# Keys and values in paired halves, tokens transposed on chip, halo tiles two by two, and two probability transposes moved

**Profiler page.** How to read it: one execution, slowest core, us unless ns; L and a number is a source line. 1 busy time by engine, 2 the same in 40 slices (tenths; PEclk the granted TensorE clock), 3 DMA queues, 4 the chain that set the end, 5 groups by cost and what they waited for, 6 DMA issues and landing times.

```text
span 253.7 us, 3127 instructions; the slowest of 8 cores (252.2 to 253.7 us)
## 1 busy us (share of the span) xinstructions
PE 242.8 (96%) x1158; PEld 188.6 (74%) x1158; DVE 209.4 (83%) x194; ACT 183.6 (72%) x200; POOL 11.8 (5%) x28
## 2 busy tenths in 40 slices
PE   7999999999899998999999999999999999999990
PEld 6766768775578766788888877888888888887870
DVE  4592689575999999998899988999999969469773
ACT  4737499759897979559976675997967775295912
POOL 0403120220000000000000000000000000000000
PEclk9999999999999999999999999999999999999997
DMA  6999999999999999999999999999999999996002
GB/s 146 309 343 330 336 348 336 340 332 348 326 328 340 331 346 333 366 324 295 332 324 358 327 348 344 331 350 332 348 338 353 335 322 338 340 357 218 5 0 83
DMA packets 12974, 77.59 MB, mean 306 GB/s; under 512 B 1440, under 2 KB 1696, under 8 KB 4256
## 3 DMA queue, kind: packets, MB, share of 16 engines
q1 hardware_dynamic: 12672, 77.07, 90.9%
q10 hardware_dynamic: 288, 0.34, 0.5%
HBM read 76.87 MB, written 0.52 MB: 305 GB/s over the span
## 4 chain that ended last, share of the span: by engine, by line
PE 72%; DVE 17%; issue 5%; ACT 2%; DMA 2%; SPq 0%; DVEq 0%; ACTq 0%
PE proj_ps L380 36%; PE sum_ps L400 11%; PE wide_ps L380 10%; DVE w_lo L951 10%; PE wide_ps L400 4%; PE sum_ps L380 4%; PE turn_ps L438 3%; DMA h_f<-in_xt_own 2%; DVE row_max L1038 1%; DVE scores L1036 1%; ACT w_hi L700 1%; PE sum_ps L541 1%; PE turn_ps L460 1%; DVE h_f L1071 1%; PE sum_ps L460 1%
## 5 line engine op out<-in xcount | busy, mean ns | idle before, releaser
L951 DVE TENSOR_TENSOR w_lo<-w_raw,w_hi 128x2048 fp32r<-128x2048 f32 (+2 forms) x82 | 162.2, 2018 | 21.9 <-ACT w_hi L700 9.4
L700 ACT ACTIVATE w_hi<-w_raw 128x2048 fp32r<-128x2048 f32 (+1 forms) x80 | 133.9, 1720 | 11.9 <-DMA w_raw<-in_w_stream 6.3
L380 PE MATMUL proj_ps<-w_hi,a_hi 128*128 128x512 f32 x160 | 45.1, 404 | 0.0
L380 PE MATMUL proj_ps<-w_hi,a_lo 128*128 128x512 f32 x160 | 43.1, 391 | 0.0
L380 PE MATMUL proj_ps<-w_lo,a_hi 128*128 128x512 f32 x160 | 43.1, 391 | 0.0
L380 PEld LDWEIGHTS proj_ps<-w_hi,a_hi 128*128 128x128 f32 x160 | 28.5, 188 | 8.9 <-issue 3.2
L380 PEld LDWEIGHTS proj_ps<-w_lo,a_hi 128*128 128x128 f32 x160 | 29.9, 188 | 6.9 <-DVE w_lo L951 0.5
L380 PEld LDWEIGHTS proj_ps<-w_hi,a_lo 128*128 128x128 f32 x160 | 30.0, 188 | 6.8 <-DVE a_lo L963 0.2
L400 PE MATMUL sum_ps<-w_hi,b_hi 128*128 128x512 f32 x44 | 17.2, 391 | 0.0
L400 PE MATMUL sum_ps<-w_hi,b_lo 128*128 128x512 f32 x44 | 17.1, 389 | 0.0
L400 PE MATMUL sum_ps<-w_lo,b_hi 128*128 128x512 f32 x44 | 12.3, 389 | 0.0
(11 more groups left out here) (159 smaller groups left out, 265.1 us busy)
## 6 DMA issues: line engine op xcount, KB each, us to landing
w_raw<-in_w_stream SPq DMA_DIRECT2D x68, 1024.0 KB, 16.8
w_raw<-in_w_stream SPq DMA_DIRECT2D x12, 256.0 KB, 7.9
h_f<-in_xt_own SPq DMA_DIRECT2D x2, 256.0 KB, 4.3
hp_f<-in_xt_prev SPq DMA_DIRECT2D x2, 256.0 KB, 8.1
x<-in_x_own SPq DMA_DIRECT2D x1, 512.0 KB, 25.0
u_t<-in_g_final SPq DMA_DIRECT2D x1, 512.0 KB, 11.8
out_tokens<-x SPq DMA_DIRECT2D x1, 256.0 KB, 2.8
out_tokens<-x ACTq DMA_DIRECT2D x1, 256.0 KB, 3.2
```

The lines of the kernel that those rows point to most:

```text
L380: last = nc.tensor.matmul(out, st[:, k, :], weights[meets_low][:, cols(k)], start=(k == 0 and j == 0), stop=(k == KT - 1 and j == len(pass ...
L700: nc.scalar.activation(w_hi[i % HI_SLOTS][:, part], w_raw[i % RAW_SLOTS][:, part], ACT.Copy).then_inc(w_hi_ready, step)
L951: V.tensor_tensor(lo, raw, hi.bitcast(F32), ALU.subtract).then_inc(w_lo_ready, end - first)
```

**Starting point.**

| what | value |
|---|---|
| measured time, median of 3 | 255.57 us (255.1 to 255.81) |
| profiled execution: its time, span of the slowest core | 255.45 us, 253.7 us |
| granted TensorE clock, 8 cores | 0.993 to 0.999 |
| TensorE matmul busy | 242.8 us (96%), 1158 instructions |
| VectorE busy | 209.4 us (83%) |
| ScalarE busy | 183.6 us (72%) |
| queue of the loads | 77.07 MB, 90.9% of 16 engines' span |
| DMA rate, 40 slices | 146 and 309 GB/s in the first two, then 295 to 366, until slice 36 |
| ScalarE's `w_hi` copies: idle before them, waiting for the loads | 6.3 us |
| chain that ended last | PE 72%, DVE 17%, issue 5%, ACT 2%, DMA 2% |

**Computes.**

```python
h = rms_norm(x, g_mix)
cb, cc, cx, q, k, v, gate_c, gate_a = split(h @ w_in)
conv_out = (cb * causal_conv3(cc * cx, conv_w)) @ w_conv_out      # 3 taps: needs the 2 tokens before
attn = sliding_window_attention(rotary(q), rotary(k), v, sinks)   # window 128: own and previous block
attn_out = attn @ w_attn_out
x = x + (sigmoid(gate_c) * conv_out + sigmoid(gate_a) * attn_out) @ w_o
h = rms_norm(x, g_ffn)
x = x + (silu(h @ w_gate) * (h @ w_up)) @ w_down
return rms_norm(x, g_final)
```

**Patch.** For keys and values each eighth of the weights now meets the own and the previous tokens in turn, so the previous tokens are loaded and split earlier. The load of `x` (512 KB) goes; TensorE transposes the loaded `h_f` instead, half of it after warm-up matmul 17 and half inside keys and values, and ScalarE copies it to `x`. There are 20 warm-up matmuls for 34. A halo half is eight matmuls of 256 columns for four of 512: the column groups now hold two feature tiles for each of the two column halves, `halo_c` is 256 wide, and `turn_halo` transposes two blocks with one matmul against a wider `halo_pick`. `turn_probs(0)` and `turn_probs(3)` stand half a chunk later on TensorE, with their copies and masks moved on ScalarE and VectorE.

```diff
-WARM_UP = 34
+WARM_UP = 20
...
             load_turned(h_f, xt_own_d, 0, xt_loaded)
             load_weights(0, (0,))
+            load_turned(hp_f, xt_prev_d, 0, xt_prev_loaded)
+            load_weights(0, range(1, 4))
             load_turned(h_f, xt_own_d, 1, xt_loaded)
-            load_weights(0, range(1, 7))
-            load_turned(hp_f, xt_prev_d, 0, xt_prev_loaded)
-            load_weights(0, (7,))
             load_turned(hp_f, xt_prev_d, 1, xt_prev_loaded)
+            load_weights(0, range(4, 8))
...
-                if i == AT["gc0"]:
-                    sp.dma_start(x[:], x_own_d).then_inc(x_loaded, 16)
...
+            def turn_tokens(half):
+                pe.wait_ge(xt_loaded[half], 16)
+                pe.wait_ge(first_table_loaded, 16)
+                turn(f"x_{half}", [h_f[:, 4 * half + j, :] for j in range(4)])
+
+            for n in range(WARM_UP):
+                nc.tensor.matmul(sum_ps[:, 0:N], w_hi[2][:, 0:P], w_hi[2][:, 0:N], start=True, stop=True)
+                if n == 16:
+                    turn_tokens(0)
...
-                for j in range(4):
-                    rows = slice(HALO_COLS * j, HALO_COLS * (j + 1))
-                    k = 4 * half + j
-                    last = nc.tensor.matmul(halo_out[HALO_OF.index(name)][rows, :], halo[:, k, :],
-                                            w_raw[i % RAW_SLOTS][:, cols(k)], start=(half == 0), stop=(half == 1))
+                for step in range(2):
+                    for j in range(4):
+                        rows = slice(HALO_COLS * j, HALO_COLS * (j + 1))
+                        k, col = 4 * half + 2 * (j // 2) + step, j % 2 * 2 * P
+                        last = nc.tensor.matmul(halo_out[HALO_OF.index(name)][rows, 0:2 * P], halo[:, k, :],
+                                                w_raw[i % RAW_SLOTS][:, k * N + col:k * N + col + 2 * P],
+                                                start=(half == 0 and step == 0), stop=(half == 1 and step == 1))
...
-            k8("kv", [(kv_ps[1], OWN, ()), (kv_ps[0], PREV, ())], ready=("h0", "prev0"), steps=KT)
+                for k in range(KT):
+                    half = k // 4
+                    new = k % 4 == 0
+                    pe.wait_ge(w_hi_ready, k + 1)
+                    both(k, a_hi, b_hi, hi, ...)
+                    both(k, a_lo, b_lo, hi, ...)
+                    pe.wait_ge(w_lo_ready, k + 1)
+                    last = both(k, a_hi, b_hi, lo)
+                    if k == KT // 2 - 1:
+                        turn_tokens(1)
...
-                    for j in range(4):
-                        last = nc.tensor.matmul(halo_ps[:, w * 4 + j, :], halo_c[:, w, j * P:(j + 1) * P], halo_pick,
-                                                start=True, stop=True)
+                    for j in range(2):
+                        last = nc.tensor.matmul(halo_ps[:, w * 4 + 2 * j:w * 4 + 2 * j + 2, :],
+                                                halo_c[:, w, j * P:(j + 1) * P], halo_pick, start=True, stop=True)
...
-            own_k8("cx1", between=lambda: turn_probs(0, (q_t_ready, 1)))
+            own_k8("cx1")
             score(2)
+            turn_probs(0, (q_t_ready, 1))
             turn_u(0, (q_t_ready, 2))
...
-            own_k8("gc0", between=lambda: turn_probs(3, (pt_all_ready, 3)))
+            own_k8("gc0")
             weigh_values(2)
+            turn_probs(3, (pt_all_ready, 3))
...
+            for half in range(2):
+                act.wait_ge(turned, TURN[f"x_{half}"])
+                copy(x[:, cols(half)], turn_ps[half][:].rearrange("p k t -> p (k t)"), x_ready)
...
-                copy(halo_c[:, which % 2, :], halo_out[which], halo_read, rstd_halo[:])
+                copy(halo_c[:, which % 2, :], halo_out[which][:, 0:2 * P], halo_read, rstd_halo[:])
...
             gain_first(h_g, h_f, 0, xt_loaded)
             low_h(0)
             split_low(0, 0, 1)
+            gain_first(hp_g, hp_f, 0, xt_prev_loaded)
+            low_prev(0)
+            for part in range(1, 4):
+                split_low(0, part, part + 1)
             gain_first(h_g, h_f, 1, xt_loaded)
...
```

More of the change, by code:

```diff
@@ L70 @@
 AHEAD = HI_SLOTS
-WARM_UP = 34
-TURNS = ["k", "q0", "q1", "p0", "u0", "p1", "p2", "u1", "p3", "cb0",
+WARM_UP = 20
+TURNS = ["x_0", "x_1", "k", "q0", "q1", "p0", "u0", "p1", "p2", "u1", "p3", "cb0",
          "cb1", "merged0", "merged1", "x2_0", "x2_1"] + [f"act{p}" for p in range(PAIRS)]
 TURN = {name: i + 1 for i, name in enumerate(TURNS)}
-SPLITS = ["h0", "h1", "prev0", "prev1", "y0", "y1", "attn0", "attn1", "merged0", "merged1", "h2_0", "h2_1"]
+SPLITS = ["h0", "prev0", "h1", "prev1", "y0", "y1", "attn0", "attn1", "merged0", "merged1", "h2_0", "h2_1"]
 SPLITS += [f"act{p}" for p in range(PAIRS)]
@@ L85 @@
 FIRST_TABLE = {"ident": P, "gains": 2 * KT}
-TABLE = {"keep_cur": P, "take_cur": P, "halo_rows": P, "halo_pick": HALO_TOKENS, "prev_bias": 1, "rope_cos": 2 * ROT,
+TABLE = {"keep_cur": P, "take_cur": P, "halo_rows": P, "halo_pick": 2 * HALO_TOKENS, "prev_bias": 1, "rope_cos": 2 * ROT,
          "rope_sin": 2 * ROT, "conv_w": TAPS * KT, "sinks": N_HEADS}
@@ L94, in columns, with block_kernel @@
         at += width
-def block_kernel(nc, x_own_d, xt_own_d, xt_prev_d, w_stream, g_final_d, first_table_d, table_d, out_d):
+def block_kernel(nc, xt_own_d, xt_prev_d, w_stream, g_final_d, first_table_d, table_d, out_d):
     with ExitStack() as ctx:
@@ L145, in block_kernel @@
         x_gain = tanh_c
-        halo_c = tanh_c[:].rearrange("p (w n) -> p w n", w=2)
+        halo_c = tanh_c[:, 0:N].rearrange("p (w n) -> p w n", w=2)
         branch = pt_cur[0][:].rearrange("p t q -> p (t q)")
@@ L178, in block_kernel @@
         sum_ps = psum("sum_ps", [P, 2 * N])
-        x_loaded = sem("x_loaded")
+        x_ready = sem("x_ready")
         xt_loaded, xt_prev_loaded = ([sem(f"{n}_loaded{half}") for half in range(2)] for n in ("xt", "xt_prev"))
@@ L188, in block_kernel @@
         chunk_done = sem("chunk_done")
-        setup_done, warmed_up = sem("setup_done"), sem("warmed_up")
+        setup_done = sem("setup_done")
         turned = sem("turned")
@@ L352, in _ @@
             OWN = ((a_hi, 0, 0), (a_lo, 1, 0), (a_hi, 0, 1))
-            PREV = ((b_hi, 0, 0), (b_hi, 0, 1), (b_lo, 1, 0))
             CONV = ((b_hi, 0, 0), (b_lo, 1, 0), (b_hi, 0, 1))
@@ L445, in _ @@
             pe.wait_ge(setup_done, 2)
-            for _ in range(WARM_UP):
-                last = nc.tensor.matmul(sum_ps[:, 0:N], b_hi[:, 0, :], b_hi[:, 0:4, :], start=True, stop=True)
-            last.then_inc(warmed_up, 1)
+            def turn_tokens(half):
[6 more added lines that the diff above has]
+                    turn_tokens(0)
             def own_bank(name):
@@ L465, in own_k8, with keys_and_values, both @@
                 k8(name, [own_bank(name)], **how)
-            k8("kv", [(kv_ps[1], OWN, ()), (kv_ps[0], PREV, ())], ready=("h0", "prev0"), steps=KT)
+            def keys_and_values():
+                hi, lo = w_hi[0], w_lo[0]
+                def both(k, own, prev, w, own_split=None, prev_split=None):
+                    if own_split:
+                        pe.wait_ge(*own_split)
+                    nc.tensor.matmul(kv_ps[1], own[:, k, :], w[:, cols(k)], start=(k == 0 and own is a_hi and w is hi),
+                                     stop=(k == KT - 1 and w is lo))
+                    if prev_split:
+                        pe.wait_ge(*prev_split)
+                    return nc.tensor.matmul(kv_ps[0], prev[:, k, :], w[:, cols(k)],
+                                            start=(k == 0 and prev is b_hi and w is hi), stop=(k == KT - 1 and w is lo))
+                for k in range(KT):
+                    half = k // 4
+                    new = k % 4 == 0
+                    pe.wait_ge(w_hi_ready, k + 1)
+                    both(k, a_hi, b_hi, hi, (split_hi, SPLIT[f"h{half}"]) if new else None,
+                         (split_hi, SPLIT[f"prev{half}"]) if new else None)
+                    both(k, a_lo, b_lo, hi, (split_lo, SPLIT[f"h{half}"]) if new else None,
+                         (split_lo, SPLIT[f"prev{half}"]) if new else None)
+                    pe.wait_ge(w_lo_ready, k + 1)
+                    last = both(k, a_hi, b_hi, lo)
+                    if k == KT // 2 - 1:
+                        turn_tokens(1)
+                last.then_inc(chunk_done, 1)
+            keys_and_values()
             def sum_squares():
@@ L482, in squares_and_halo @@
                 sum_squares()
+                pe.wait_ge(x_ready, 2)
                 halo_half("cx0", 0)
@@ L708, in split_h @@
             def split_h(half):
-                act.wait_ge(gained, half + 1)
+                act.wait_ge(gained, 2 * half + 1)
                 copy(tiles(a_hi, half), tiles(h_g, half), split_hi)
             def split_prev(half):
-                act.wait_ge(warmed_up, 1)
-                act.wait_ge(gained, half + 3)
+                act.wait_ge(gained, 2 * half + 2)
```

(49 more changed lines are left out.)

**Outcome.** Run time went up by 5.5%.

The kernel after took 269.49 us (269.4 to 273.62) against 255.37 us, a ratio of 1.0549 (95% interval 1.052 to 1.0577): 5.5% slower, where 250.2 us was forecast.

What follows compares the result with a forecast made beforehand. TensorE was taken to bound the kernel, with the weight stream just ahead; -3.0 (start) - 1.9 + 0.4 (halo) - 2.9 (probabilities) = -7.4 us, 2 us taken back, -5.4 us: 250.2 us, range 247.2 to 253.6.

Steps and rivals of the forecast that it cites:

- The start: Warm-ups, keys and values: fourteen fewer warm-ups -3.2 us, token transposes +1.3 us, stalls gone by pairing -1.1 us; -3.0 us.
- the sum: TensorE in all: -3.0 - 1.9 + 0.4 - 2.9 = -7.4 us, with 2 us taken back, -5.4 us.
- Halo transposes: Transposes of the halo on TensorE fall from 32 passes to 16; these took 3.7 us: -1.9 us.
- Halo products: Halo matmuls on TensorE: same columns, twice the matmuls of half the width; +0.4 us for all four.
- The rival forecast: Halo products cost by the matmul, not the column: 64 more passes, +7.7 us, 258 us; slower at all 0.04.
- The waits of the probability transposes: Two probability transposes waited 2.9 us for VectorE's scaled scores; placed later they find them ready: -2.9 us.
- 2 us given back: Taken back from TensorE's gain: 2 us for the weight stream reaching the splits later and new waits at w_lo.
- The way to a slower kernel that the prediction named: In the halo products: cost by the matmul and not by the column, +7.7 us, 258 us; slower at all 0.04.

Runs made afterwards that it cites:

- half by half: Kernel after, 48 keys-and-values matmuls as 12 own then 12 previous per feature half: 251.64 us, clock fallen 269.67; with 34 warm-ups 252.09 to 252.3, fallen 271.69 to 287.15.

**Why the prediction was wrong.**

The prediction forecast 250.2 us, and the kernel took 269.49 us. **The main cause is the granted TensorE clock.** With the change, two to four cores drop from clock 1.00 to 0.81 soon after their first real matmul (6.8 us on core 2) and stay there for most of the kernel (160 us, 15.7 to 175.3 us, on core 2). Those cores end at 267 to 268 us, the untouched ones at 248 us, and the slowest core is the time. With three waits added to TensorE in keys and values, about 2 us in all, and nothing else changed in the program, the clock stayed up in four executions of four and the kernel took 251.2 us. Those four ran on another chip than most of the executions in which the clock fell; on their chip it fell in one of four executions of the change with the matmuls of keys and values in another order. That the waits alone keep the clock up is well supported, then, but was not shown on one and the same chip.

Step by step:

- The start: fewer warm-ups, token transposes added, and the stalls of keys and values taken away by pairing the halves, -3.0 us together. The size was right on the undisturbed cores: the stage behind it began 3.0 us earlier by their median (2.3 us on core 0). **This is the step that failed**, since it counted a start without waits as a gain only, and put its effect on the clock at nothing; the fall cost 19 us on the cores that it took. Before, seven of the eight cores waited 0.6 to 2.2 us in keys and values, between 12 and 19 us. With the paired order and these waits gone (a few cores still waited, about 1 us, at their first matmuls) the clock fell in 15 executions of 15 over three kernels: the change, 5; the kernel before with only the new keys and values and 20 warm-ups, 6; the change with 34 warm-ups, 4. In the profiled execution of the kernel with only the new keys and values and 20 warm-ups, the cores that fell (4 to 7) waited only at their first matmuls, near 9 us. Of the other die, where none fell, the weight loads of cores 2 and 3 waited 0.9 and 1.0 us near 14.7 us, and cores 0 and 1 hardly at all, so a wait on the core itself does not tell which cores fall. With the paired order and pauses: 0 of 4. With the order of before and its waits: 0 of 24 in the kernel before, 0 of 4 with only loads, splits and matmul order of this stage undone, 1 of 4 with the whole start undone.
- What the sum assumed without saying so: that the clock would stay at the 0.99 of the profile before. Nothing there showed a fall, but also nothing showed the load that the new start makes.
- Halo transposes, counted as -1.9 us: 3.7 to 2.0 us, -1.7 us. Halo products, counted as +0.4 us: 1.92 to 1.93 us for cc0, so nothing. The rival forecast, a cost by the matmul and not by the column (+7.7 us), is refuted by the same row: 32 passes of 256 columns take what 16 of 512 took (the trace lists two passes for each of these matmuls).
- The waits of the probability transposes go, counted as -2.9 us: only a third of it came. The wait for scaled scores went from 2.9 to 0.9 us, and 1.1 us of waits for masked probabilities came in its place, since copy and mask now stand just before their use. That is -0.9 us. Halo and probabilities together, with the start of before, gave 252.91 us in the median of the executions at full clock, against 255.34 us: 2.4 us for 4.4 us counted.
- The sum, -7.4 us on TensorE with 2 us given back, -5.4 us in all: the undisturbed cores gained 4.8 us (253.1 to 248.3 us, medians). The parts as measured are -3.0 - 1.7 - 0.9 = -5.6 us, so 0.8 us was given back. That -4.8 us lies near -5.4 us is in part luck: the probabilities brought 2.0 us less than counted, and 1.2 us less was given back.
- The way to a slower kernel that the prediction named was the wrong one.

What the fall costs can be read too. Matmuls start 0.26 us apart for 0.23 us; over 160 us that is about 160 x (1 - 0.23/0.26) = 18 us (an estimate), and the disturbed cores ran 19 us longer. The loads slowed to 228 to 295 GB/s only some 80 us after the fall, so they did not cause it.

Rivals that the runs ruled out: the density of the kernel behind the start (halo and probabilities alone: 0.99 to 1.00 in three of four executions, while the start alone fell in six of six); the float32 token transposes, which ended just before the fall in the kernel after (left out, it fell in six of six; kept with the old order, in none of four); VectorE's load (idle when the clock fell with 34 warm-ups). The fall moved by 2.9 us when real matmuls began 2.65 us later behind more warm-ups on zeros, so it follows the real data.

The pairing at every matmul may be a part of it: with no waits and 34 warm-ups the paired order fell in four of four, the same matmuls half by half in three of six. These are too few to show it. Whether something in the pairing matters (the repeated moving weights, or the two banks in turn) was not tried and stays open, as does why the fall takes some pairs of cores and not others.

The Trainium skill's page "TensorE: Matmul & The Clock Gate", Part 1, describes a peak-current limiter that takes a die to 13/16 of its clock, 0.8125, when at least three of its cores run dense matmuls, and says that all-zero operands do not trip it. The level agrees with the 0.81 here, and the zeros of the warm-up agree with the fall that waited for real data. Three things differ, and the runs decide: dense matmuls on all eight cores ran at 0.99 for the whole of the kernel before, in the profiled execution the fall took two cores of each die (2 and 3, 6 and 7), and it ended after 160 us with the load unchanged.

**What to carry to other kernels.**

When a change makes all cores start real matmuls at about the same time and with hardly a wait, look at each core's granted clock before its busy time: one fall near the start can last most of the kernel. A time that is worse than before while some cores got faster is the sign of it. Try a few short waits in the first microseconds of the real work; here 2 us of them bought 18 us. Repeat the run, since near the edge a kernel falls in some executions only.

**What the runs showed of the hardware.**

- The low clock was held 160 us and then left with TensorE as busy as before: 15.7 to 175.3 us on core 2 of the kernel after, and until about 178 us in the run with 34 warm-ups, where it began at 18.6 us.
- A clock 19% lower (0.81 for 1.00) cost about 12% of TensorE's pace: matmuls stood 0.26 us apart for 0.23 us.
- The fall came in pairs of neighbouring cores: 2 and 3, 4 and 5, 6 and 7 fell together, and the other pair of a die often stayed at 0.99.
- Two falls were longer: 286.28 us with clocks of 0.82 over the whole span (cores 4 to 7, the start of before with the rest of the change), and 287.15 us with 0.81 on cores 6 and 7 (keys and values half by half, 34 warm-ups). Means so low leave under 20 us at full clock (an estimate from the means). No trace shows when these two began, so whether they are the same event as the others is open. A third, 273.62 us with 0.86 on cores 4 to 7 of the kernel after, lies between.
- A float32 matmul with 32 stationary columns in four column groups costs by its columns: eight matmuls of 256 columns took 1.07 us, and four of 512 took 1.06 us.
